# First feed-forward of a two-layer encoder: order of the first loads and of the first weight slices

### What is the reference?

```python
def rmsnorm(x, g):
    xf = x.astype(jnp.float32)
    y = xf * lax.rsqrt(jnp.mean(xf * xf, axis=-1, keepdims=True) + EPS)
    return y.astype(x.dtype) * g

def swiglu(h, wg, wu, wd):
    return (jax.nn.silu(h @ wg) * (h @ wu)) @ wd

# run_trunk, per layer l of 2 (D_MODEL 1024, D_FF 2816):
x = x + 0.5 * swiglu(rmsnorm(x, prm['ffn1_g'][l]), prm['ffn1_wg'][l], prm['ffn1_wu'][l], prm['ffn1_wd'][l])
...   # the mixer of the layer, then a second feed-forward
```

### What does the change do?

x tile 0 is loaded with no weights beside it for its first four chunks. Slice 0 is then loaded in two halves, gate first, with a wait of its own for each. Slices 1, 2 and 3 are each issued behind the squares of x tiles 1, 2 and 3. The first four slices are walked by a list. The sums, Ln/Exp and the VectorE part of each next norm get new places in it. GpSimd squares chunks 2 and 5 instead of 6 and 7.

```diff
-FIRST = 3
+FIRST = [(0, 0), (0, 1), (1, 0), (1, 1), (0, 2), (1, 2), (2, 0), (2, 1), (2, 2), (0, 3), (1, 3), (2, 3), (3, 0), (0, 4), (1, 4),
+         (2, 4), (3, 1), (3, 2), (3, 3), (3, 4)]
+SUMS_BEHIND_GATE = {(1, 1): 2, (1, 3): 4}
+SUMS_BEHIND_UP = {(0, 0): 1, (2, 0): 3}
+SQUARES_AHEAD = {(1, 1): 2, (2, 0): 3, (1, 3): 4}
+NORMED_BEHIND = {(0, 0): 1, (1, 1): 2, (2, 1): 3, (2, 3): 4}
+POOL_SQUARES = (2, 5)
...
@@ TensorE, one step @@
-                if t == 0:
+                if i == f == t == 0:
+                    pe.wait_ge(*of("load gate", 0))
+                elif t == 0:
                     pe.wait_ge(*of("load", "wgu", i, f))
...
                 proj(b, w[:, 0], t, xn, [0, 2, 3, 5][i] if f == 0 else None).then_inc(*sig(f"ps{b}", "gate", i, f, t))
-                if f == i == 0 and t < 4:
-                    norm_tile(0, t + 1)
+                if i == 0 and (f, t) in SUMS_BEHIND_GATE:
+                    norm_tile(0, SUMS_BEHIND_GATE[f, t])
+                if i == f == t == 0:
+                    pe.wait_ge(*of("load", "wgu", 0, 0))
                 take(2 + b, ("h", i, f, t))
                 proj(2 + b, w[:, 1], t, xn).then_inc(*sig(f"ps{2 + b}", "up", i, f, t))
+                if i == 0 and (f, t) in SUMS_BEHIND_UP:
+                    norm_tile(0, SUMS_BEHIND_UP[f, t])
...
@@ ScalarE @@
+                    if i == 0 and (f, t) in SQUARES_AHEAD:
+                        norm_squares(0, SQUARES_AHEAD[f, t], x_loaded, own_squares)
                     act.wait_ge(*of("gate", i, f, t))
...
-                    if i == f == 0 and t < 4:
-                        norm_rstd(0, t + 1)
-                    if i == 0 and f == FIRST - 1 and t < 3:
-                        norm_squares(0, t + 2, x_loaded, range(6))
+                    if i == 0 and (f, t) in SUMS_BEHIND_GATE:
+                        norm_rstd(0, SUMS_BEHIND_GATE[f, t])
+                    if i == 0 and (f, t) in SUMS_BEHIND_UP:
+                        norm_rstd(0, SUMS_BEHIND_UP[f, t])
...
@@ VectorE, behind the product of a step @@
-                        if i == 0 and f < 2 and t < 4:
-                            for c in range(4 * f, 4 * f + 4):
-                                norm_part(0, t + 1, c)
+                        if i == 0 and (f, t) in NORMED_BEHIND:
+                            for c in range(DC):
+                                norm_part(0, NORMED_BEHIND[f, t], c)
...
@@ GpSimd @@
-            load(0, 2)
...
-            squares(0)
-            load(2, 3)
-            squares(1)
-            load(3, 4)
-            for t in (2, 3, 4):
+            pool.wait_ge(*of(*x_loaded(3, 0)))
+            pool.dma_start(out=wA(("wgu", 0, 0))[:, 0].rearrange("p c j -> p (c j)"), in_=wgu_in[0, 0][:, 0:1024]).then_inc(
+                *dsig("pmv0", "load gate", 0))
+            pool.dma_start(out=wA(("wgu", 0, 0))[:, 1].rearrange("p c j -> p (c j)"), in_=wgu_in[0, 0][:, 1024:2048]).then_inc(
+                *dsig(f"loadA{place[('wgu', 0, 0)][1]}", "load", "wgu", 0, 0))
+            for t in range(5):
                 squares(t)
+                if 1 <= t < 4:
+                    load(t, t + 1)
```

More of the change, by code:

```diff
@@ L226, in ffn_jobs @@
     return jobs
-FIRST = 3
+FIRST = [(0, 0), (0, 1), (1, 0), (1, 1), (0, 2), (1, 2), (2, 0), (2, 1), (2, 2), (0, 3), (1, 3), (2, 3), (3, 0), (0, 4), (1, 4),
[5 more added lines that the diff above has]
+POOL_SQUARES = (2, 5)
 EARLY = 2
 def ffn_steps(i):
-    steps = [("gu", 0, fl, t) for t in range(5) for fl in range(FIRST)] if i == 0 else []
+    steps = [("gu", 0, fl, t) for fl, t in FIRST] if i == 0 else []
     for kind, gi, fl in ffn_jobs():
@@ L238, in ffn_steps @@
             steps.append((kind, gi, None, None))
-        elif i > 0 or gi > 0 or fl >= FIRST:
+        elif i > 0 or gi > 0 or fl > 3:
             steps += [(kind, gi, fl, t) for t in range(5)]
@@ L1109, in ffn_first @@
                 ffn_silus(i, 0, EARLY)
+            own_squares = [c for c in range(DC) if c not in POOL_SQUARES]
             def ffn_silus(i, lo, hi):
@@ L1352, in odd_out @@
                 tail(5, x_ready, lambda: ffn_first(3), 3)
-            norm_squares(0, 0, x_loaded, range(6))
+            norm_squares(0, 0, x_loaded, own_squares)
             norm_rstd(0, 0)
-            norm_squares(0, 1, x_loaded, range(6))
+            norm_squares(0, 1, x_loaded, own_squares)
             ffn(0)
@@ L1984, in squares @@
                     pool.wait_ge(*of("ss", 0, t - 1))
-                for c in (6, 7):
+                for c in POOL_SQUARES:
                     pool.wait_ge(*of(*x_loaded(c, t)))
```

### Where does the old version spend its time?

The page is one execution under the profiler, slowest core; times in us unless marked ns, Lnnn a source line. Parts: engine busy times, 40 slices in busy tenths (PEclk is TensorE's granted clock), DMA queues, the critical chain, the costliest instruction groups (busy, mean ns, idle before and its releaser), DMA issues.

```text
span 2650.8 us, 46614 instructions; the slowest of 8 cores (2643.5 to 2650.8 us)
## 1 busy us (share of the span) xinstructions
PE 2573.4 (97%) x15779; PEld 1441.5 (54%) x15779; DVE 1232.3 (46%) x2266; ACT 765.3 (29%) x1457; POOL 273.5 (10%) x408
## 2 busy tenths in 40 slices
PE   6999999998999899999999999999999999999998
PEld 3555555555455455555555555555555555555554
DVE  4333242766777744424244442424376762423426
ACT  5111102324777843010113301010253451011013
POOL 2321201023000000000000000000001410000000
PEclk9999999999999999999999999999999999999998
DMA  6522314345034403130321213032272633132113
GB/s 161 93 50 53 65 22 71 104 45 99 22 60 85 79 17 60 25 56 17 60 41 25 45 25 56 17 52 46 62 201 64 180 76 53 20 61 36 25 33 129
DMA packets 113661, 165.07 MB, mean 62 GB/s; under 512 B 45504, under 2 KB 82912, under 8 KB 112544
## 3 DMA queue, kind: packets, MB, share of 16 engines
q0 software_dynamic: 51568, 95.19, 22.7%
q1 hardware_dynamic: 60720, 65.20, 7.9%
q10 hardware_dynamic: 1152, 1.70, 0.2%
HBM read 208.78 MB, written 39.15 MB: 94 GB/s over the span
## 4 chain that ended last, share of the span: by engine, by line
PE 91%; ACT 2%; DVE 2%; issue 2%; DMA 2%; POOL 1%; SPq 0%; ACTq 0%; DVEq 0%; POOLq 0%
PE ps L597 91%; DVE arena L1384 1%; ACT arena L1207 1%; DMA xT<-xT_in 0%; DMA vv<-arena 0%; POOL arena L1930 0%; ACT xT L1187 0%; DMA kT<-arena 0%; DVE arena L1622 0%; DMA yT<-arena 0%; ACT arena L1220 0%; DVE arena L1607 0%; DVE arena L1615 0%; ACT arena L1196 0%; ACT L1096 0%
## 5 line engine op out<-in xcount | busy, mean ns | idle before, releaser
L597 PE MATMUL ps<-arena,poolA 128*128 128x416 bf16 (+1 forms) x8480 | 1511.2, 339 | 10.4 <-DVE arena L1384 4.2
L597 PEld LDWEIGHTS ps<-arena,poolA 128*128 128x128 bf16 x8480 | 828.2, 98 | 667.3 <-issue 26.5
L597 PE MATMUL ps<-arena,poolB 128*128 128x416 bf16 (+2 forms) x4128 | 723.1, 333 | 0.8 <-ACT arena L1207 0.4
L1415 DVE TENSOR_TENSOR arena<-ps,arena 128x416 bf16<-128x416 f32 (+1 forms) x440 | 258.2, 588 | 931.4 <-PE ps L597 929.5
L1121 ACT ACTIVATE arena<-ps 128x416 bf16<-128x416 f32 (+1 forms) x440 | 226.2, 515 | 1400.7 <-PE ps L597 1392.1
L597 PEld LDWEIGHTS ps<-arena,poolB 128*128 128x128 bf16 x4128 | 394.6, 98 | 315.1 <-issue 10.5
L1432 DVE SCALAR_TENSOR_TENSOR xT<-ps,xT 128x416 f32<-128x416 f32 (+1 forms) x640 | 376.3, 588 | 206.4 <-PE ps L597 206.0
L597 PE MATMUL ps<-xT 128*128 128x128 bf16 (+3 forms) x848 | 192.3, 302 | 18.8 <-ACT arena L1207 6.8
L1979 POOL DMA_DIRECT2D poolA<-wgu x88 | 48.1, 548 | 1536.0 <-PE ps L597 1535.2
L1622 DVE TENSOR_REDUCE arena<-ps 128x1 f32<-128x512 f32 (+2 forms) x320 | 181.2, 606 | 30.8 <-PE ps L597 27.1
L1384 DVE SCALAR_TENSOR_TENSOR arena<-xT,pv_sb,arena 128x416 bf16<-128x416 f32 (+3 forms) x280 | 173.4, 651 | 45.0 <-ACT arena L1098 43.3
(11 more groups left out here) (157 smaller groups left out, 861.8 us busy)
## 6 DMA issues: line engine op xcount, KB each, us to landing
poolA<-wgu POOLq DMA_DIRECT2D x88, 512.0 KB, 6.2
poolB<-wd POOLq DMA_DIRECT2D x88, 256.0 KB, 10.3
xT<-xT_in SPq DMA_DIRECT2D x32, 208.0 KB, 12.6
yT<-arena SPq DMA_DIRECT2D x32, 208.0 KB, 2.1
xT<-x_even SPq DMA_DIRECT2D x6, 1032.0 KB, 7.2
toeplitz<-arena SPq DMA_DIRECT2D x32, 160.0 KB, 6.2
poolA<-ewa POOLq DMA_DIRECT2D x10, 512.0 KB, 7.1
xT<-toeplitz SPq DMA_DIRECT2D x4, 1280.0 KB, 20.1
```

The costliest lines, as they stand in the source:

```text
L597: return pe.matmul(out, lhsT=lhsT, rhs=rhs, start=start, stop=stop, skip_group_check=True)
L1415: dve.tensor_tensor(out=hT[gi % 2][:, fl, t0:t0 + m], in0=PS[2 + b][:, :m], in1=sg[b][:, :m], op=ALU.mult).then_inc(*sig("h", "h", i, f, t))
```

### What were the times without the change?

| | |
|---|---|
| time, median of 3 runs | 2657.69 us (2654.32 to 3059.49) |
| profiled execution, its time / span of its slowest core | 2652.31 / 2650.8 us |
| TensorE matmuls busy | 2573.4 us, 97% of the span |
| VectorE / ScalarE / GpSimd busy | 46% / 29% / 10% |
| last chunk of x tile 0 is in | 17.9 us |
| first gate matmul | 22.59 us |
| TensorE at work without a gap from | 27.77 us |
| weight slices 0 and 1 / 2 / 3 issued | 1.55 / 19.73 / 26.56 us |

### What happened to the run time?

The kernel now needs 0.61% more time.

The change made the kernel slower: ratio 1.0061, 95% interval 1.0047 to 1.0075, so 16 us more (12 to 20) on 2655 us. In three of its six runs, the profiled one among them, the cores of one die or of both ran at a lower granted clock throughout, so the ratio is not taken from the plain median (2800.02 us) but from the other three runs (2670.74, 2672.14 and 2673.54 us) beside those of the kernel before of the same kind (2653.40 to 2657.69 us), and the trace is read on core 7, whose die was not slowed. Core 7 has a span of 2667.9 us, 17.1 us more than it took before.

A forecast was written before the change was run, and what follows sets the result against it. Start bound first by the landing of x tile 0, then its norm; TensorE has no gap from 27.77 us. -4.5 + 8 + 4.5 + 2.5 + 1 = +11.5 us, taken as 9: 2666 us, range 2655 to 2675.

The forecast's parts named there:

- x tile 0 lands 4.5 us earlier, and that is won: At the start: x tile 0, without two weight slices beside it, lands near 13.5 us instead of 17.9; 4.5 us won.
- The norm of tile 1 costs 6 us, and 2 more for the slow matmuls: After up (0, 0): nothing covers tile 1's norm, and gates follow VectorE, about 6 us; slow matmuls, some 2 more.
- Tile 2 about 4.5, tile 3 about 2.5, tile 4 about 1: Later norms: tile 2 covered only by up (1, 1), tile 3 behind product (2, 1): 4.5, 2.5, tile 4 1 us.
- Sum 11.5; I take 9, as some terms may overlap: Whole kernel: won and lost terms sum to +11.5 us, taken as 9 since some may overlap with the loads.
- The other side, 2653 us: Strongest contrary case: tile 0 loads at 250 GB/s and more, TensorE starts 8 us earlier, norms hide better: 2653 us.

### Why the prediction had the direction right and the size too small

The prediction was slower by about 9 us, 2666 us in a range of 2655 to 2675; the change is slower by 16 us, at 2672.14 us.

**Main cause.** In the kernel before, the norm of each next x tile runs during three steps of matmuls (8.6 us). The new order takes x tile 1 right after x tile 0 in slice 0 and does the norms of tiles 2 to 4 shortly ahead of their use, so TensorE stands behind them: 22.9 us lost over the four tiles, against 5.7 us won at the start, both counted in the starts of the matmuls on core 7. With the new order alone, and the old loads, the kernel was 22 us slower (ratio 1.0083). With the whole change, but with the matmuls of slices 0 to 3 reading tile 0 so that none waits for a later norm, it was within its uncertainty of the kernel before (1.0012, 0.9986 to 1.0037), against 1.0061 for the whole change.

**"x tile 0 lands 4.5 us earlier, and that is won": nearly right in size, wrong in its make-up.** The tile landed 5.6 us earlier (12.3 instead of 17.9 us; by the rates it was reckoned from, 2.0 MB are in at 14.2 us and not at 13.5) and the lead behind the first 24 matmuls was 5.7 us. But the first gate was only 2.6 us earlier, since its weights took 11 us to land. Another 2.2 us came because the gates of tile 0, whose norm was long done, no longer followed VectorE (3.3 us from the first gate to the next group, wait included, instead of 5.5), and 1.0 us because fewer of the sixteen matmuls behind them ran at the slow pace. With tile 0 loaded first and slice 0 in halves behind it, but the old order of steps and slices 1 and 2 issued at once, nothing was won (1.0004): the weights then landed beside x tile 1, and the up matmuls of slice 0 on tile 0 started at 30.83 us against 30.36 on the same core before. An earlier tile 0 was thus worth nothing in the old order.

**"The norm of tile 1 costs 6 us, and 2 more for the slow matmuls": right.** It cost 6.7 and 2.0. The durations in the trace of the kernel before were enough for it: table load 1.28 us, Ln and Exp 0.52 each, first VectorE part 0.6, and VectorE parts 0.585 us apart.

**"Tile 2 about 4.5, tile 3 about 2.5, tile 4 about 1": the mechanism was right, the sizes too small.** This is the step that missed most. They cost 7.2, 5.1 and 1.9 us. The slow matmuls had been named behind the first pause only; they came behind the pauses of tiles 2 and 3 too, 2.0 and 1.5 us, and tile 3 also paid the full 2.9 us of eight paced gates. The granted clock on core 7 was 0.50 at 33 to 39, at 54 to 56 and at 75 to 77 us, each time behind a pause. Behind the fourth it stayed at 1.00. The Trainium skill, "TensorE: Matmul & The Clock Gate", Part 1, puts it so: "the default state is throttled, and activity releases the throttle". By that rule each pause can bring the slow pace back, and the trace agrees for three of the four. When otherwise useless matmuls were put into the pauses, the granted clock stayed at 1.00 behind the second and the third, which took 2.2 and 1.7 us less with the same matmuls, and the whole kernel was about 5.6 us faster by the ratios (1.0040 against 1.0061, intervals that overlap); at the first pause the clock still fell on three of the six cores read.

**"Sum 11.5; I take 9, as some terms may overlap": wrong.** Nothing overlapped. TensorE walks its list in order, each pause stands behind the one before, and the costs less the lead add up to the measured 17.1 us within 0.1 us. The discount had no row behind it. From the 9 us forecast to the 17 measured it is 6.9 us by the four tiles (0.7, 2.7, 2.6 and 0.9) and 2.5 us by the discount, less 1.2 us by the lead.

**The other side, 2653 us** ("tile 0 alone loads at 250 GB/s, and the norms hide better"), had half of its condition: tile 0 landed earlier than I took it to, at 12.3 us, while the queues moved 175 GB/s on average. The first gate came 2.6 us earlier and not 8, and the norms did not hide.

### What carries over to other kernels?

Before a load is moved forward to let an engine start earlier, follow the same bytes to the next thing that needs them: here the first gate moved forward by 2.6 us (core 7) and, with the loads alone, by 5.3 (core 3), and in the old order the second tile took it all back. When steps are reordered, count for each producer chain how much work of the critical engine stands between its start and its first use; here three steps of 2.87 us hid it, one up group of 1.4 us did not, and each exposed chain cost 5 to 9 us. A pause of TensorE is to be charged with its own length, with the matmuls that afterwards follow the producer's pace, and, where the clock falls in it, with the slow matmuls behind it, each time anew.

### What did the runs show of the hardware?

- The clock fell not only in an empty pause. At tile 3 of the changed kernel TensorE was idle for only 0.60 us and then ran gates 0.56 us apart; on core 7 the granted clock was 1.00 until 73 us and 0.50 at 75 to 77 us, it fell between 73 and 74 us (mean 0.83), as the paced gates ended. On core 5 the same sequence stayed at 1.00: the 17 matmuls from there took 3.15 us, against 4.83 us on core 7.
- At the start the granted clock reads 1.00 in the kernel before, but the first dense matmuls ran at half speed (eight sums in 2.98 us at 28 us, in 1.57 us at 40 us), and so it is in the changed kernel (eight gates in 2.93 us at 20 us). Before its first change the recorded clock did not match the pace of the matmuls in either trace; their distance shows it.
- In the changed kernel 256 KB of weights took 11 us to land while the core's queues moved 210 to 223 GB/s in all (9 to 20 us, core 7): the load was issued behind four chunks of tile 0, but x chunks that SyncE had already queued landed beside it. "DMA: Bandwidth & Descriptors" of the Trainium skill, section Queues, rings and completion order, says that an engine goes round between the queues it has work for; the trace fits that, since the half arrived at 19.9 us while x tiles were still being issued up to 39 us, but no run here tests it.
